# Hybrid decoder layer on 8 cores: the projections' piece ahead of the weighted values in each attention step

## Chip, cores and metric

The kernel runs on one Trainium2 chip as one program on all 8 cores. The metric is device time in microseconds of the slowest core, the median over runs. The cores do not talk to each other: each computes 256 of the 2048 output tokens, and recomputes what it needs of the earlier tokens.

## The reference

One layer of a decoder: a norm and one input projection into four parts, a pooling mixer beside stick-breaking attention, an output projection, then a gated MLP with a causal convolution of width 3. Cut to the part around the change:

```python
h = rmsnorm(x, norm_mix_pre[l])
proj = h @ w_in[l]                      # u_pool, q, k, v
pool_out = multiscale_pool(u_pool, w_pool[l])
...
z = einsum('bhqd,bhkd->bhqk', qi, kf) * scale
log_1m_beta = where(causal, log_sigmoid(-z), 0.0)
stick = cumsum(log_1m_beta, axis=3, reverse=True) - log_1m_beta
a = where(causal, exp(log_sigmoid(z) + stick), 0.0)
attn_out = einsum('bhqk,bhkd->bhqd', a, vf)
...
mix = merged @ w_out[l]
x = x + rmsnorm(mix, norm_mix_post[l])
up = causal_depthwise_conv(rmsnorm(x, norm_ffn_pre[l]) @ w_up[l], conv_w[l], conv_b[l])
x = x + rmsnorm((silu(gate) * val) @ w_down[l], norm_ffn_post[l])
```

Inputs and outputs are float32; d_model is 1024, with 8 attention heads of 64 and sequence 2048.

## The kernel before, in words

Every product is made of three matmuls of split operands (a high part in TensorE's rounded float32, and what it leaves, the low part): `three`, lines 1412 to 1417. ScalarE writes a high part by a copy, VectorE or GpSimd the low part by a subtraction.

**Groups and units.** A core's queries are its own 256 tokens and 2 halo tokens before them. Keys and values come in 8 sub-blocks of 256 tokens, from the core's own (0) backwards to 7. The work of sub-block g on the attention is a group of units (line 85): 4 pairs of heads by 2 blocks of 128 queries, and from g = 1 on one small unit for the halo tokens, third in its group. There are 71 units. A unit needs six stages on four engines:

- TensorE `scores` (L1516): q times k into a bank of z_ps.
- ScalarE `sigmoids` (L650, two activations, L663 and L664), which waits for the scores.
- VectorE `scan` (L974): two running products (L995), one for each head.
- GpSimd `weigh` (L1295): the product with beta (L1310).
- TensorE `turn` (L1545): transposes of the weights into wT_ps (L1561; the halo's L1555). ScalarE `high_weight` (L666) and VectorE `low_weight` (L999; L1008 for a pair) split them out of PSUM into wT.
- TensorE `weigh_values` (L1564): for two units at once, or a halo unit, the weights times the values into one of two banks of o_ps (L1583; the halo's L1574). It waits for `lo_done`, that is for `low_weight` of the unit. VectorE `add_output` (L1011) then adds the bank to o_acc (L1028; the halo's L1019 and L1021).

**Steps.** All engines go through one list of steps (line 106), written (s, j): step (s, j) carries the j-th unit of group s-1 and one piece of the projections of sub-block s. For s = 2 to 6 the pieces are five parts of the values V at j = 0 to 4 (parts of 2, 2, 2, 1 and 1 of the 8 slices of d_model) and the keys K of the four pairs at j = 5 to 8, called K0 to K3 here, with a small product R, the spread of the norm's factors, ahead of K0. For s = 1 there are 8 steps, with V at j = 0 to 3 and keys from j = 4. At s = 7 V takes four parts, the keys stand at j = 4 to 7, and the pooling mixer's first input U0 at j = 8. Then 12 steps of a tail follow (line 121) with the last group's units, the pooling mixer and half of the output projection.

**Order in a step i.** TensorE (L1596): `scores(i)`, `turn(i - 2)`, `weigh_values` of unit i - 3 where it closes a pair or is the halo's, then the projections' piece. VectorE (L1128): first what the piece of step i - 1 left (`low_v` for the values, L937; `take_spread`, L931; `take_k` and `low_k`, L947 and L954), then `scan(i)`, `low_weight(i - 2)`, `add_output` of unit i - 3, then odd work (`spread`, the low parts of the pooling's inputs). ScalarE: what the piece left (`high_v`, L632; `high_k`, L640 and L641), `sigmoids(i)`, `high_weight(i - 2)`, copies of the next inputs, and in steps (3, j) and (5, j), j = 4 to 7, a sum of squares (L620). Each engine runs its list in order.

`weigh_values` falls into the steps j = 4 and 6 of s = 1, and j = 0, 2, 4, 5 (the halo's) and 7 of s = 2 to 7.

**Banks of the projections.** The pieces use the two banks of pj_ps in turn, by `start_use` (L1407): a piece waits until what the bank held before has been taken out. So R waits for `v_done` of the first half of V (its 128 first tokens), K0 for that of the second half, K1 for R, K2 for K0, K3 for K1; the next sub-block's V waits with its first half for K2 and with its second for K3 (`kst_done`, given by `take_k`).

Of the kernel before, what the change touches and what calls it, by code (L numbers as in the profile page):

```python
# [62 lines left out]
def build(nc, a, out):  # L63
# [30 lines left out]
    value_at = {u: v for v, u in enumerate(closing)}  # L94
# [11 lines left out]
    steps = []  # L106
# [3 lines left out]
    for s in range(1, n_sub):  # L110
# [8 lines left out]
        for j, u in enumerate(group):  # L119
            steps.append((s, j, work[j]))  # L120
    tail = [[("U", 1)], [("U", 2)], [("G", 0), ("U", 3)], [("G", 1)], [("G", 2)], [("G", 3)], [("WP", 0)], [("WP", 1), ("WP", 2)],
            [("WP", 3)], [("SSP",), ("WP", 4), ("WP", 5)], [("WP", 6)], [("WP", 7)]]
    for j, work in enumerate(tail):
        steps.append((n_sub, j, work))
    assert len(steps) >= n_units + 3
    for v, u in enumerate(closing):
        if u > last_unit[n_sub - 2]:
            add_step[u + 3 - last_unit[n_sub - 2] - 1] = v
# [43 lines left out]
    with stack:  # L172
# [293 lines left out]
        with nc.Block() as block:  # L466
# [422 lines left out]
            def _(dve):  # L889
# [238 lines left out]
                for i, (s, j, work) in enumerate(steps):  # L1128
# [21 lines left out]
                            halo_queries()  # L1150
                    if 0 <= i - 2 < n_units:
                        low_weight(i - 2)
                    if i - 3 in value_at:
                        add_output(value_at[i - 3])
                    if roots_at(s, j):
                        reciprocals(root_index[roots_at(s, j)[0]])
# [25 lines left out]
                for b in range(kc):  # L1182
# [8 lines left out]
                    elif b in FOLD_AFTER:  # L1191

                        i = FOLD_AFTER.index(b)
# [51 lines left out]
                for j in range(n_ff):  # L1245
# [16 lines left out]
                    if j % 3 == 0 and 0 < j <= 3 * 2 * blocks:  # L1262
                        i = j // 3 - 1
# [142 lines left out]
            def _(pe):  # L1406
# [189 lines left out]
                for i, (s, j, work) in enumerate(steps):  # L1596
                    if i < n_units:
                        scores(i)
                    if 0 <= i - 2 < n_units:
                        turn(i - 2)  # L1600
                    if i - 3 in value_at:
                        weigh_values(value_at[i - 3])
                    for item in work:
                        if item[0] == "V":
                            values_of(item[1], item[2])
                        elif item[0] == "R":
                            spread(item[1])
                        elif item[0] == "K":
                            keys_of(item[1], item[2])
                        elif item[0] == "U":  # L1610
                            pool_input(item[1])
                        elif item[0] == "G":
                            pool_group(item[1])
                        elif item[0] == "SSP":
                            sum_squares(use_of[item], sq4, group_sq)
                        elif item[0] == "WP":
                            out_block(0, item[1])


                def mix_squares(i):  # L1620
# [30 lines left out]
                for j in range(n_ff):  # L1651
# [24 lines left out]
                    if j % 3 == 2 and j < 3 * 2 * blocks:  # L1676

                        i = j // 3
# [107 lines left out]
```

How the kernel before makes its waits and increments, by code:

```python
            @block.sync  # L469
# [1 line left out]
                def load_x(i):  # L471
                    if i >= n_sub * (kc // 2) + 2:
                        sp.wait_ge(xo_lo_done, i - n_sub * (kc // 2) - 1)
                    elif i >= 2:
                        sp.wait_ge(x_lo_done, i - 1)
                    _, _, width, tokens = x_part(i)
                    rows = a["xT"][(i % (kc // 2)) * 2 * P:(i % (kc // 2) + 1) * 2 * P, tokens]
                    sp.dma_start(x_f[i % 2][:, :, 0:width], rows.rearrange("(c p) t -> p c t", p=P)).then_inc(x_in[i % 2], 16)
# [1 line left out]
                def load_w(i):  # L481
                    if i >= W_RING:
                        sp.wait_ge(w_lo_done, i - W_RING + 1)
                    sp.dma_start(w_st[i % W_RING][:, :], a[("w_v", "w_k", "w_q")[i // kc]][i % kc]).then_inc(w_in[i % W_RING], 16)
# [1 line left out]
                def load_u(b):  # L486
                    if b >= 2:
                        sp.wait_ge(wu_lo_done, b - 1)
                    f, _, _ = u_block(b)
                    sp.dma_start(f, a["w_u"][b]).then_inc(wu_in[b % 2], 16)
# [1 line left out]
                def load_rows(i):  # L492
                    if i >= 2:
                        sp.wait_ge(sq_done, i - 1 if i < 4 else i)
                    s, b = divmod(i, blocks)
                    first = ctx - (s + 1) * SUB + b * P
                    sp.dma_start(rows_buffer(i)[:, :], a["x_rows"][first:first + P, :]).then_inc(xn_in[rows_side(i)], 16)
# [49 lines left out]
                sp.wait_ge(a_done, n_q)
                sp.wait_ge(weight_done, n_units)
```

## Time and profile before

| what | value |
|---|---|
| runs | 626.13, 627.87, 628.16 us; median 627.87 |
| profiled execution | 626.56 us, its slowest core (5) spans 624.8 us; the eight spans lie between 617.4 and 624.8 us |
| granted clock | 0.974 of full speed on core 5 over the span |
| busy on core 5 | PE 562.2 us (90%), PEld 522.2 (84%), DVE 440.7 (71%), ACT 369.4 (59%), POOL 223.8 (36%) |
| first step with a unit, first step of the tail | 60.7 us, 333.0 us |
| after the attention | the output projection's second half and the norms to about 447 us, the MLP to the end |

A time in the trace is counted from the span's start on core 5. PE is TensorE's matmuls and PEld its weight loads; the profile counts the two apart, and one instruction of either starts before the one ahead has ended. A view of one engine in order of time shows each instruction's start, its duration, its name as line, operation and tiles, and in brackets how long the engine had been idle before it and what ended that.

### The profile page before, as it was taken

The numbers are of one execution on the slowest core, as the hardware profiler recorded it, in microseconds if no ns is written. First come the engines' busy times: TensorE is split into PE (matmuls) and PEld (weight loads), VectorE is DVE, ScalarE is ACT, GpSimd is POOL, SyncE is SP. The second block draws the span as 40 slices with busy tenths as digits, with TensorE's granted clock in tenths as the row PEclk, the third lists the DMA queues.
The fourth block names the chain that finished last, engine by engine and source line by source line (L and its number), as shares of the span: only waits on it lengthen the run. The fifth ranks groups of instructions, "written<-read, shape, count | busy, mean of one in ns | idle before, by whom it ended". The sixth has DMA issues, their size and how long they took to land.

```text
span 624.8 us, 10774 instructions; the slowest of 8 cores (617.4 to 624.8 us)
## 1 busy us (share of the span) xinstructions
PE 562.2 (90%) x3900; PEld 522.2 (84%) x3900; DVE 440.7 (71%) x730; ACT 369.4 (59%) x685; POOL 223.8 (36%) x334
## 2 busy tenths in 40 slices
PE   3979899999999999999998888845899999999996
PEld 2778698898988989889888888844899999998885
DVE  2466765777667776677678889887898877773444
ACT  4584667556675566755455667553676666663433
POOL 2002344426244362443225754462044433441000
PEclk9998899999999999999998989979899999999999
DMA  5961133102311033120034012623766655553511
GB/s 162 262 231 52 34 120 101 35 2 86 118 35 36 2 97 106 36 71 1 2 105 153 20 61 74 221 99 96 275 209 196 192 182 176 195 174 125 184 58 67
DMA packets 30323, 69.43 MB, mean 111 GB/s; under 512 B 2752, under 2 KB 13248, under 8 KB 30272
## 3 DMA queue, kind: packets, MB, share of 16 engines
q1 hardware_dynamic: 30272, 68.76, 34.5%
q8 instruction: 31, 0.51, 0.3%
q14 instruction: 20, 0.16, 0.1%
HBM read 67.70 MB, written 1.05 MB: 110 GB/s over the span
## 4 chain that ended last, share of the span: by engine, by line
PE 32%; DVE 11%; ACT 3%; issue 2%; DMA 1%; POOL 1%; DVEq 0%; ACTq 0%; POOLq 0%
PE pj_ps L1694 5%; PE z_ps L1694 5%; PE pj_ps L1415 3%; PE pj_ps L1416 3%; PE pj_ps L1417 3%; PE wT_ps L1415 2%; PE wT_ps L1416 2%; PE wT_ps L1417 2%; PE o_ps L1415 2%; PE o_ps L1417 2%; PE o_ps L1416 2%; DVE stick L995 2%; DVE wo_lo L1059 1%; DVE mix L1201 1%; DMA wo_f<-in_w_out 1%
## 5 line engine op out<-in xcount | busy, mean ns | idle before, releaser
L1310 POOL TENSOR_TENSOR weight<-beta,stick 128x512 f32<-128x512 f32 (+2 forms) x71 | 72.6, 1023 | 174.4 <-DVE stick L995 93.4
L995 DVE TENSOR_TENSOR_SCAN stick<-z_ps,carry,beta 128x256 f32<-128x256 f32 (+1 forms) x128 | 86.8, 719 | 21.5 <-ACT z_ps L664 21.1
L1415 PE MATMUL pj_ps<-x_hi,wk_hi 128*128 128x256 f32 x224 | 65.1, 291 | 0.0
L1399 POOL TENSOR_TENSOR f_f<-conv,conv 128x256 f32<-128x256 f32 x22 | 31.5, 1432 | 89.1 <-ACT conv L870 55.0
L1416 PE MATMUL pj_ps<-x_lo,wk_hi 128*128 128x256 f32 x224 | 63.3, 283 | 0.0
L1417 PE MATMUL pj_ps<-x_hi,wk_lo 128*128 128x256 f32 x224 | 63.3, 283 | 0.0
L1415 PE MATMUL pj_ps<-wv_hi,x_hi 128*128 128x512 f32 x128 | 52.9, 414 | 11.3 <-DVE wv_lo L893 11.3
L1293 POOL TENSOR_TENSOR x_lo<-x_f,x_hi 128x512 fp32r<-128x512 f32 (+2 forms) x32 | 38.8, 1213 | 53.9 <-ACT x_hi L600 53.9
L1583 PE MATMUL o_ps<-wT,v_both 128*128 128x256 f32 (+1 forms) x256 | 39.5, 298 | 14.2 <-DVE wT L1008 14.2
L663 ACT ACTIVATE beta<-z_ps 128x512 f32<-128x512 f32 (+1 forms) x64 | 37.4, 584 | 24.0 <-PE z_ps L1542 23.2
L1417 PE MATMUL pj_ps<-wv_hi,x_lo 128*128 128x512 f32 x128 | 51.5, 403 | 0.0
L1416 PE MATMUL pj_ps<-wv_lo,x_hi 128*128 128x512 f32 x128 | 51.4, 401 | 0.0
L1583 PEld LDWEIGHTS o_ps<-wT,v_both 128*128 128x128 f32 x256 | 33.2, 194 | 18.1 <-DVE wT L1008 17.8
L954 DVE TENSOR_TENSOR k_both<-kst,k_both 64x256 fp32r<-64x256 f32 x64 | 26.9, 420 | 28.2 <-ACT k_both L641 27.7
L640 ACT ACTIVATE k_both<-kst 64x256 fp32r<-64x256 f32 x32 | 13.3, 416 | 55.3 <-DVE kst L947 55.3
L805 ACT ACTIVATE up_hi<-up_f 128x1024 fp32r<-128x1024 f32 x30 | 31.7, 1056 | 19.8 <-PE wT_ps L1417 10.9
L1416 PEld LDWEIGHTS pj_ps<-x_lo,wk_hi 128*128 128x128 f32 x224 | 42.9, 192 | 0.0
L1415 PEld LDWEIGHTS pj_ps<-x_hi,wk_hi 128*128 128x128 f32 x224 | 42.9, 191 | 0.1
L1417 PEld LDWEIGHTS pj_ps<-x_hi,wk_lo 128*128 128x128 f32 x224 | 42.9, 191 | 0.0
L1008 DVE TENSOR_TENSOR wT<-wT_ps,wT 128x512 fp32r<-128x512 f32 (+1 forms) x64 | 41.4, 647 | 0.0
L1561 PE MATMUL wT_ps<-const_f,weight 128*128 128x128 f32 x248 | 38.6, 278 | 1.1 <-DVE qst L964 1.1
L1078 DVE TENSOR_TENSOR up_lo<-up_f,up_hi 128x1024 fp32r<-128x1024 f32 x26 | 32.1, 1235 | 8.8 <-ACT up_hi L805 8.6
(296 smaller groups left out, 1873.5 us busy)
## 6 DMA issues: line engine op xcount, KB each, us to landing
up_f<-in_w_up SPq DMA_DIRECT2D x30, 512.0 KB, 4.2
xn<-in_x_rows SPq DMA_DIRECT2D x14, 512.0 KB, 3.4
mix<-in_w_up SPq DMA_DIRECT2D x14, 512.0 KB, 3.9
up_f<-in_w_down SPq DMA_DIRECT2D x14, 512.0 KB, 3.5
x_f<-in_xT SPq DMA_DIRECT2D x24, 256.0 KB, 2.7
wo_f<-in_w_out SPq DMA_DIRECT2D x16, 256.0 KB, 2.9
mix<-in_w_down SPq DMA_DIRECT2D x6, 512.0 KB, 3.4
w_st<-in_w_v SPq DMA_DIRECT2D x8, 256.0 KB, 7.6
```

The costliest lines, as they stand in the source:

```text
L663: act.activation(unit_view(beta[u % 2], u, 0, w), z, ACT.Sigmoid, scale=scale)
L995: last = dve.tensor_tensor_scan(stick[u % 2][rows, e, SUB - w:SUB][:, ::-1], rest[:, ::-1], beta[u % 2][rows, e, 0:w], start, ALU.mult, AL ...
L1008: dve.tensor_tensor(dst[:, :, 0:nb, 1, at], wT_ps[u % 2].rearrange("p (e b q) -> p e b q", e=2, b=blocks)[:, :, 0:nb, :], as_f32(dst[:, :, ...
L1078: dve.tensor_tensor(up_lo[q % 4][:, :, :], staged(q), as_f32(up_hi[q % 4][:, :, :]), ALU.subtract).then_inc(up_rest(q)[0], 1)
L1293: pool.tensor_tensor(lo, x_f[i % 2][:, :, 0:width], as_f32(hi), ALU.subtract).then_inc(x_lo_done, 1)
L1310: pool.tensor_tensor(unit_view(weight[u % 2], u, 0, w), unit_view(beta[u % 2], u, 0, w), unit_view(stick[u % 2], u, SUB - w + 1, w), ALU.m ...
L1415: pe.matmul(bank, w_hi, m_hi, start=first, stop=False)
L1416: pe.matmul(bank, w_hi, m_lo, start=False, stop=False)
L1417: return pe.matmul(bank, w_lo, m_hi, start=False, stop=last)
L1561: m = pe.transpose(wT_ps[u % 2][:, at:at + P], weight[u % 2][:, e, b * P:(b + 1) * P], ident)
L1583: m = pe.matmul(o_ps[v % 2][:, e * SUB + first:(e + 1) * SUB], v_both[g % 2][:, b, 2 * p + e, :, :], slot[:, e * blocks + b, part, first:] ...
L1694: return pe.matmul((pj_all, z_all)[t][:, cs], f[:, k, t * P:(t + 1) * P], down_part(own_w, ring_w, k)[:, cs], start=(k == 0 and x == 0), s ...
```

## The change

In every step ahead of the tail TensorE does the piece of the projections before `weigh_values`, and VectorE runs `add_output` one step later, so that it still finds the bank filled. In the tail the order stays as it was; at the tail's first step both rules apply, so that no sum is left out.

```diff
@@ -123,6 +123,7 @@
     for j, work in enumerate(tail):
         steps.append((n_sub, j, work))
     assert len(steps) >= n_units + 3
+    tail_start = len(steps) - len(tail)
@@ -1150,7 +1151,9 @@
                     if 0 <= i - 2 < n_units:
                         low_weight(i - 2)
-                    if i - 3 in value_at:
+                    if i <= tail_start and i - 4 in value_at:
+                        add_output(value_at[i - 4])
+                    if i >= tail_start and i - 3 in value_at:
                         add_output(value_at[i - 3])
@@ -1598,7 +1601,7 @@
                     if 0 <= i - 2 < n_units:
                         turn(i - 2)
-                    if i - 3 in value_at:
+                    if i >= tail_start and i - 3 in value_at:
                         weigh_values(value_at[i - 3])
                     for item in work:
@@ -1615,6 +1618,8 @@
                         elif item[0] == "WP":
                             out_block(0, item[1])
+                    if i < tail_start and i - 3 in value_at:
+                        weigh_values(value_at[i - 3])
```

Three places show it in the order of the instructions; lines in the changed kernel are 3 higher on TensorE and 1 higher on VectorE.

TensorE in step (3, 4), before: the end of the scores, the halo's transposes, the weighted values (o_ps), the start of V's last part (wv).

```order
L1542 MATMUL z_ps<-k_both,q_lo 128x256
L1555 MATMUL wT_ps<-const_f,weight 128x16 x2
L1583 MATMUL o_ps<-wT,v_both 128x256 x8
L1415 MATMUL pj_ps<-wv_hi,x_hi 128x512
L1416 MATMUL pj_ps<-wv_lo,x_hi 128x512
```

The same step in the changed kernel: V's two halves of three matmuls follow the transposes, and the weighted values stand between them and the next step's scores.

```order
L1558 MATMUL wT_ps<-const_f,weight 128x16 x2
L1418 MATMUL pj_ps<-wv_hi,x_hi 128x512
L1419 MATMUL pj_ps<-wv_lo,x_hi 128x512
L1420 MATMUL pj_ps<-wv_hi,x_lo 128x512
L1418 MATMUL pj_ps<-wv_hi,x_hi 128x512
L1419 MATMUL pj_ps<-wv_lo,x_hi 128x512
L1420 MATMUL pj_ps<-wv_hi,x_lo 128x512
L1586 MATMUL o_ps<-wT,v_both 128x256 x8
L1541 MATMUL z_ps<-k_both,q_hi 128x256
```

TensorE in step (3, 5), before: transposes, the halo's weighted values, R (const_f, rb), the start of K0 (wk).

```order
L1561 MATMUL wT_ps<-const_f,weight 128x128 x4
L1574 MATMUL o_ps<-haloT,v_both 128x4 x16
L1448 MATMUL pj_ps<-const_f,rb 128x128 x2
L1415 MATMUL pj_ps<-x_hi,wk_hi 128x256
L1416 MATMUL pj_ps<-x_lo,wk_hi 128x256
```

In the changed kernel R and K0 come straight behind the transposes, and the halo's sixteen matmuls go behind K0.

```order
L1564 MATMUL wT_ps<-const_f,weight 128x128 x4
L1451 MATMUL pj_ps<-const_f,rb 128x128 x2
L1418 MATMUL pj_ps<-x_hi,wk_hi 128x256
L1419 MATMUL pj_ps<-x_lo,wk_hi 128x256
L1420 MATMUL pj_ps<-x_hi,wk_lo 128x256
```

VectorE from the scan of step (3, 3) to the start of step (3, 6), before: an output sum stands behind the halo's low part in step (3, 4), and the halo's own sums (L1019, L1021) in step (3, 5).

```order
L995 SCALAR_TENSOR_TENSOR stick0<-z_ps,carry,beta0 128x256 x2
L1008 TENSOR_TENSOR wT0<-wT_ps,wT0 128x4x128
L995 SCALAR_TENSOR_TENSOR stick1<-z_ps,carry,beta1 128x256 x2
L1003 TENSOR_TENSOR haloT<-wT_ps,haloT 128x16x2
L1028 TENSOR_TENSOR o_acc<-o_acc,o_ps 128x2x256
L937 SCALAR_TENSOR_TENSOR v_both1<-pj_ps,stat,v_both1 128x8x64 x2
L995 SCALAR_TENSOR_TENSOR stick0<-z_ps,carry,beta0 128x256 x2
L1008 TENSOR_TENSOR wT1<-wT_ps,wT1 128x4x128
L1019 TENSOR_TENSOR o_acc<-o_acc,o_ps 128x8x2
L1021 TENSOR_TENSOR o_acc<-o_acc,o_ps 128x8x2
L931 COPY rstd_b1<-pj_ps 128x256
```

In the changed kernel one sum has come into step (3, 3) from the step before it, the sum of step (3, 4) has gone to step (3, 5), behind V's low parts (L938), and the halo's sums have left for step (3, 6).

```order
L996 SCALAR_TENSOR_TENSOR stick0<-z_ps,carry,beta0 128x256 x2
L1009 TENSOR_TENSOR wT0<-wT_ps,wT0 128x4x128
L1029 TENSOR_TENSOR o_acc<-o_acc,o_ps 128x2x256
L996 SCALAR_TENSOR_TENSOR stick1<-z_ps,carry,beta1 128x256 x2
L1004 TENSOR_TENSOR haloT<-wT_ps,haloT 128x16x2
L938 SCALAR_TENSOR_TENSOR v_both1<-pj_ps,stat,v_both1 128x8x64 x2
L996 SCALAR_TENSOR_TENSOR stick0<-z_ps,carry,beta0 128x256 x2
L1009 TENSOR_TENSOR wT1<-wT_ps,wT1 128x4x128
L1029 TENSOR_TENSOR o_acc<-o_acc,o_ps 128x2x256
L932 COPY rstd_b1<-pj_ps 128x256
L948 TENSOR_TENSOR kst0<-pj_ps,rstd_b1 128x256
```

## Rows read from the trace of the kernel before

**Rows 1.** The waits of TensorE's matmuls, longest total first (total us, times, longest us).

```profile
PE o_ps L1583 <- DVE wT L1008: 14.2, 17, 2.4
```

**Rows 2.** Stretch of one group: PE, PEld, DVE, ACT, POOL busy; granted clock, DMA share, GB/s.

```profile
136.00:175.00 39.00, 37.56 (x270) 35.02 (x270) 27.65 (x52) 25.36 (x50) 16.52 (x32) 1.00 0.25 82
```

**Rows 3.** PEld in order of time: late weight loads of the weighted values.

```profile
79.11 0.99 PEld L1583 LDWEIGHTS o_ps<-wT,v_both 128*128 128x128 f32 x8 [1.22 <-DVE wT L1008]
88.35 0.98 PEld L1583 LDWEIGHTS o_ps<-wT,v_both 128*128 128x128 f32 x8 [0.41 <-DVE wT L1008]
97.44 0.99 PEld L1583 LDWEIGHTS o_ps<-wT,v_both 128*128 128x128 f32 x8 [0.60 <-DVE wT L1008]
114.02 1.00 PEld L1583 LDWEIGHTS o_ps<-wT,v_both 128*128 128x128 f32 x8 [1.00 <-DVE wT L1008]
136.41 0.98 PEld L1583 LDWEIGHTS o_ps<-wT,v_both 128*128 128x128 f32 x8 [0.73 <-DVE wT L1008]
152.74 1.00 PEld L1583 LDWEIGHTS o_ps<-wT,v_both 128*128 128x128 f32 x8 [0.76 <-DVE wT L1008]
...
191.71 1.00 PEld L1583 LDWEIGHTS o_ps<-wT,v_both 128*128 128x128 f32 x8 [0.96 <-DVE wT L1008]
...
291.77 1.01 PEld L1583 LDWEIGHTS o_ps<-wT,v_both 128*128 128x128 f32 x8 [0.73 <-DVE wT L1008]
324.97 1.00 PEld L1583 LDWEIGHTS o_ps<-wT,v_both 128*128 128x128 f32 x8 [1.61 <-DVE wT L1008]
```

**Rows 4.** PE in order of time: steps (3, 4) to (3, 6), the first matmul of each kind.

```profile
153.78 0.39 PE L1415 MATMUL pj_ps<-wv_hi,x_hi 128*128 128x512 f32 x1
...
155.17 0.28 PE L1538 MATMUL z_ps<-k_both,q_hi 128*128 128x256 f32 x1
...
156.00 1.93 PE L1574 MATMUL o_ps<-haloT,v_both 128*128 128x4 f32 x16
157.79 0.69 PE L1448 MATMUL pj_ps<-const_f,rb 128*128 128x128 f32 x4
158.24 0.36 PE L1415 MATMUL pj_ps<-x_hi,wk_hi 128*128 128x256 f32 x1
...
161.19 0.28 PE L1538 MATMUL z_ps<-k_both,q_hi 128*128 128x256 f32 x1
```

**Rows 5.** ACT in order of time: a square and V's high parts in steps (3, 4) and (3, 5).

```profile
152.97 1.07 ACT L620 ACTIVATE xn<-xn 128x1024 f32<-128x1024 f32 x1
153.92 0.20 ACT L620 ACTIVATION_READ_ACCUMULATOR xn<-xn 128x1 f32 x1
154.67 1.39 ACT L632 ACTIVATE v_both<-pj_ps,stat 128x512 fp32r<-128x512 f32 x2 [0.55 <-PE pj_ps L1417]
```

**Rows 6.** DVE in order of time: V's low parts in step (3, 5), K0 in step (3, 6).

```profile
155.39 1.45 DVE L937 SCALAR_TENSOR_TENSOR v_both<-pj_ps,stat,v_both 128x512 fp32r<-128x512 f32 x2 [0.32 <-ACT v_both L632]
...
161.39 0.42 DVE L947 TENSOR_TENSOR kst<-pj_ps,rstd_b 128x256 f32<-128x256 f32 x1 [1.73 <-PE pj_ps L1417]
```

**Rows 7.** DVE in order of time: K1, the output sum and K2, then K3 in step (4, 0).

```profile
165.73 0.42 DVE L947 TENSOR_TENSOR kst<-pj_ps,rstd_b 128x256 f32<-128x256 f32 x1
...
170.07 0.68 DVE L1028 TENSOR_TENSOR o_acc<-o_acc,o_ps 128x512 f32<-128x512 f32 x1
170.66 0.42 DVE L947 TENSOR_TENSOR kst<-pj_ps,rstd_b 128x256 f32<-128x256 f32 x1
...
175.00 0.41 DVE L947 TENSOR_TENSOR kst<-pj_ps,rstd_b 128x256 f32<-128x256 f32 x1
```

**Rows 8.** PE in order of time: step (4, 0), scores and weighted values.

```profile
173.58 0.28 PE L1538 MATMUL z_ps<-k_both,q_hi 128*128 128x256 f32 x1
...
175.13 1.21 PE L1583 MATMUL o_ps<-wT,v_both 128*128 128x256 f32 x8 [0.49 <-DVE wT L1008]
```

**Rows 9.** DVE in order of time: V's low parts of s = 1.

```profile
79.37 1.41 DVE L937 SCALAR_TENSOR_TENSOR v_both<-pj_ps,stat,v_both 128x512 fp32r<-128x512 f32 x2 [0.32 <-ACT v_both L632]
```

**Rows 10.** DVE in order of time: step (7, 7)'s start, without idle time ahead of it.

```profile
326.20 0.41 DVE L947 TENSOR_TENSOR kst<-pj_ps,rstd_b 128x256 f32<-128x256 f32 x1
```

## Prediction

> **What bounds the kernel now.** I read the waits of TensorE first, then its time in order, step by step, with VectorE and ScalarE beside it. TensorE's longest wait in total is the one that the change aims at: the weighted values wait 14.2 us in 17 places for the low part that VectorE writes [rows 1]. In a group of the attention steps TensorE is busy for 37.56 of 39 us at a granted clock of 1.00 (its level of 2.4 GHz), VectorE for 27.65, ScalarE for 25.36 [rows 2]: TensorE sets the pace, and what it idles there is nearly all this wait. The weight loads show where [rows 3]: three times in s = 1 (1.22, 0.41, 0.60 us), then twice in each group, at (s, 4) with 1.00, 0.76 or 0.96 and at (s + 1, 0) with 0.73, and 1.61 in step (7, 7). At (s, 4) there are five, for s = 2 to 6: 1.00, 0.76, 0.96, 0.76, 0.96, together 4.44; at (s, 0), s = 3 to 7, five of 0.73 (first and last shown), 3.65. The tail's waits lie outside the change.
>
> The matmuls' rows show less for the same stall: in step (4, 0) 0.49 [rows 8], where the weight loads show 0.73. Which is the loss? From scores to weighted values it takes 1.55 there (173.58 to 175.13), and 0.83 where nothing waits (155.17 to 156.00 [rows 4]): 0.72. So the weight loads' figure counts. The Trainium skill, in Perfetto Trace Analysis, section Identifying the Most-Contended Engine, says that busy time of matmuls is no good measure, as pipelined instructions look smaller, and that of weight loads is; the trace agrees, and by the matmuls the five would be worth 2.45.
>
> **The change, part by part.** It adds no instruction. Three things move: the weighted values behind the projections' piece, the output sums one step later on VectorE, and with the first the moment at which each piece starts and ends. I follow the times of before, with everything ahead of the place left as it was.
>
> *Step (s, 4): the stall goes, and K0 waits for its bank.* Take s = 3. V's last part can start at 151.98 (152.74 less 0.76) and takes 1.39 (153.78 to 155.17 [rows 4]), to 153.37. The weighted values then find their low part done, as it came at about 152.7, and take 1.04 (152.74 to 153.78). The next scores start at 154.41, 0.76 earlier. Then scores and transposes (0.83), and R could start at 155.24 and K0 0.45 later (157.79 to 158.24), at 155.69. But both need V out of their banks. Before, the halo's weighted values (156.00 to 157.79, 1.79) stood between and covered that; now they come behind K0. VectorE's two low parts ended at 156.84 [rows 6], 2.17 after the high parts began [rows 5]. Those can begin earlier now, but not before ScalarE's square and its sum's read are over, 152.97 + 1.07 and a little, 154.15: 0.52 earlier, so the second bank is free at 156.32. VectorE's list ahead is as long as before, one output sum in and one out, so it is free at 155.07 at the latest (155.39 less its wait of 0.32), which would cost 0.2 more. K0 starts at 156.37 and waits 0.68. With its 2.95 (158.24 to 161.19) and the halo's 1.79 the step ends at 161.11, before at 161.19. Of 0.76 only 0.1 is left. For s = 2, 4 and 6 there is no square, and the stall was 1.00 or 0.96: the high parts can follow V at once, and what then holds is VectorE's scan ahead; I take 0.35 of each. Sum: 2 x 0.1 + 3 x 0.35 = **1.25** of 4.44. Bounds: the whole 4.44, if the bank were free at once, and a loss of 0.44 each, if the low parts stayed at 156.84 (156.89 + 2.95 + 1.79 = 161.63 against 161.19).
>
> *Step (s, 0): the stall goes for good.* Now V goes ahead of the weighted values, and its second half waits for K3 to be taken out of its bank. Before, VectorE took K3 at 175.00 to 175.41 [rows 7], and V's second half would want the bank at 173.58 + 0.83 + 3 x 0.23 (1.39 for six matmuls) = 175.10, a wait of 0.3. But VectorE gets K0 earlier: it took it at 161.39 after 1.73 idle [rows 6], 3.15 after K0's start, and now could at 159.52. K1 then is the limit: scores at 161.11, then 0.83, 2.95 for the key, 0.20 to VectorE (161.19 to 161.39), so 165.1 instead of 165.73. From key to key VectorE takes 4.34 (161.39 to 165.73) and 0.59 more with an output sum (170.07 to 170.66). Both keys that follow together take 9.27 as before (the sum goes from the first to the second), so K3 is taken at 174.4 to 174.8. V wants it at 175.0. All five stalls go: 5 x 0.73 = **3.65**. If K3 were no earlier, 0.3 to 0.4 of each would be left, and the term 1.8.
>
> *s = 1.* K0 started right behind the weighted values, at 80.15. It needs the first half of V, whose low part ends at 79.37 + half of 1.41 = 80.1 [rows 9], so it starts no earlier, and the weighted values' 1.0 now come behind it: 1.0 lost (the 1.22 becomes K0's wait). The stalls of 0.41 and 0.60 go. Sum: **0**, bounds 1.0 either way.
>
> *s = 7.* VectorE works without a gap here but for its turns with ScalarE [rows 10], as the pooling's low parts are added; TensorE's 1.61 shows that it waits for it, and the tail begins with such a wait. The sums only change places in that list. **0**, with one sum (0.59) either way. A start that is earlier is handed on to the end, as what follows waits for VectorE, TensorE and loads that are issued by their counts.
>
> *Queues.* No DMA is issued by a moved step. SP's loads wait for GpSimd's and VectorE's counts, which move with the steps. The two banks of o_ps are added a step after they are filled and wanted two or more steps after, so TensorE does not wait for a sum; the sums themselves (0.68) lie beside its work.
>
> Sum: 1.25 + 3.65 = 4.9 us less. The profiled execution took 626.56, 1.31 under the median, so 621.7 on its scale; on the median's 627.87 less 4.9, **623.0**.
>
> **The rivals.** (1) *The stalls simply vanish.* Then 4.44 + 3.65 + 1.0 (s = 1's 0.41 and 0.60) = 9.1: 618.8. For it: low parts come well before the new place. Against: K0's bank, as above.
>
> (2) *The bubble stays and changes its name.* The two banks of the projections are the scarce thing: what was a wait for the low part is a wait for V at K0 and for K3 at V. With a small loss at (s, 4) and half of (s, 0) left, it gives back all but 1 or so: 627. For it: in step (3, 5) the old cover of 1.79 is gone, and K3 has 0.2 to spare. The Trainium skill speaks for this one: Perfetto Trace Analysis, Optimization Strategy, says that one gap that repeats on the engine that should be saturated can mean that SBUF or PSUM has no room for the next tile. By it reordering buys nothing, 627.9; here the named wait is for data, not for a bank, and only behind the change would it be for a bank.
>
> (3) *Slower: V's low parts come late.* Place: step (s, 5). The output sum moved into step (s, 3), 0.59, and ScalarE's square push V's low parts past 156.84. From there on each 0.1 costs 0.1 in front of K0, and, as K1 and K3 slip too, the same again at (s, 0). It decides at about 157.2: 0.8 lost in front of K0 and nothing won at (s, 0), five times: 4 us, 631.9. For it: VectorE's margin ahead of V's low parts is thin. Against: they waited 0.32 for ScalarE [rows 6], and V ends earlier.
>
> (4) *The change does not do what it says.* The order shows that it does; what remains is that another wait stood behind the named one: no change.
>
> **How the numbers follow.** My forecast has 0.58, rival 1 0.12, rival 2 0.20, rival 3 0.08, rival 4 0.02. The forecast's own bounds (K3 late, 1.8 instead of 3.65, up to 2 at (s, 4)) give 621.5 to 626; the range reaches to rival 1 and most of rival 2: 618.8 to 627.3. About 0.3%, 1.9 us, is what a measurement of this kernel can tell from no change. Faster by more: the forecast and rival 1, 0.70. Within: rivals 2 and 4, 0.21. Slower: rival 3, and a little of 2, 0.09.
>
> **What would show it.** Right: no wait of the weighted values for the low part before the tail but few tenths; a new wait of R or K0 for V's low parts, some 0.5 to 0.8 us in each of six groups and above 1 in s = 1; V's first matmuls at (s, 0) without a wait; a group about 1 us shorter; the tail's first step about 5 us earlier and all behind it moved by the same. Wrong: no wait at K0 (rival 1); waits for K3 at V, or a group as long as before (rivals 2 and 3); a tail that takes back what the groups gave.

## The result, and the profile after

The changed kernel takes 621.09 us (median of 4 runs, 620.23 the fastest) where the kernel before takes 627.58 on the same chip: a ratio of 0.990, with a 95% interval from 0.9874 to 0.9926, so 4.6 to 7.9 us less. One of the four runs was slow (665.07 us, with cores 0 to 3 at a granted clock of 0.82 to 0.86); the medians here and in the table below take such runs in, the ratios and their intervals leave them out. A second set of runs gave 622.45 against 628.30, 0.9908 (0.9889 to 0.9927). The profiled execution took 621.74 us, 4.8 less than that of before; its slowest core is 4, with a span of 619.9 us. The forecast was 4.9 us less.

First the waits of TensorE (total us, times, longest us), the matmuls' row and then that of the weight loads. What is left of [rows 1] lies in the tail; the new wait that repeats is R's, for V's low parts:

```profile
PE o_ps L1586 <- DVE wT L1009: 5.2, 4, 2.4
...
PEld pj_ps L1451 <- DVE v_both L938: 2.1, 6, 0.6
```

The late weight loads in order of time, which answer to [rows 3]. None of the weighted values is late before 331.17, in the tail. In their place stand K0 of s = 1 with 1.27 us, R in each group from s = 2 to 7, with 0.34, 0.27, 0.32, 0.27, 0.32 (s = 6, not shown) and 0.63, and U0 in step (7, 8) with 0.72, for the low part of its input, which VectorE writes:

```profile
79.38 0.29 PEld L1418 LDWEIGHTS pj_ps<-x_hi,wk_hi 128*128 128x128 f32 x1 [1.27 <-DVE v_both L938]
117.38 0.52 PEld L1451 LDWEIGHTS pj_ps<-const_f,rb 128*128 128x128 f32 x4 [0.34 <-DVE v_both L938]
155.08 0.52 PEld L1451 LDWEIGHTS pj_ps<-const_f,rb 128*128 128x128 f32 x4 [0.27 <-DVE v_both L938]
192.80 0.52 PEld L1451 LDWEIGHTS pj_ps<-const_f,rb 128*128 128x128 f32 x4 [0.32 <-DVE v_both L938]
230.47 0.52 PEld L1451 LDWEIGHTS pj_ps<-const_f,rb 128*128 128x128 f32 x4 [0.27 <-DVE v_both L938]
...
304.33 0.52 PEld L1451 LDWEIGHTS pj_ps<-const_f,rb 128*128 128x128 f32 x4 [0.63 <-DVE v_both L938]
326.84 0.19 PEld L1418 LDWEIGHTS pj_ps<-xo_hi,wu_hi 128*128 128x128 f32 x1 [0.72 <-DVE xo_lo L907]
331.17 1.00 PEld L1586 LDWEIGHTS o_ps<-wT,v_both 128*128 128x128 f32 x8 [2.63 <-DVE wT L1009]
```

TensorE in order of time from step (3, 4) to (3, 6), the rows that answer to [rows 4]: V's last part, weighted values, scores, R, K0, the halo's weighted values, scores.

```profile
151.55 0.50 PE L1418 MATMUL pj_ps<-wv_hi,x_hi 128*128 128x512 f32 x1
...
153.04 1.10 PE L1586 MATMUL o_ps<-wT,v_both 128*128 128x256 f32 x8
153.98 0.28 PE L1541 MATMUL z_ps<-k_both,q_hi 128*128 128x256 f32 x1
...
155.08 0.71 PE L1451 MATMUL pj_ps<-const_f,rb 128*128 128x128 f32 x4
155.74 0.39 PE L1418 MATMUL pj_ps<-x_hi,wk_hi 128*128 128x256 f32 x1
...
158.71 1.84 PE L1577 MATMUL o_ps<-haloT,v_both 128*128 128x4 f32 x16
160.41 0.36 PE L1541 MATMUL z_ps<-k_both,q_hi 128*128 128x256 f32 x1
```

The scores of step (3, 4) start at 151.22 before and at 150.76 here, so 0.46 is added to compare. K0 starts at 156.20 on that scale (forecast 156.37), the scores of (3, 6) at 160.87, 0.32 ahead of the 161.19 of before (forecast 0.1).

ScalarE and VectorE in the same steps, against [rows 5, 6]: the square, V's high parts, then VectorE's moved sum, the scan and V's low parts.

```profile
152.51 1.06 ACT L621 ACTIVATE xn<-xn 128x1024 f32<-128x1024 f32 x1
153.56 1.26 ACT L633 ACTIVATE v_both<-pj_ps,stat 128x512 fp32r<-128x512 f32 x2
...
152.15 0.68 DVE L1029 TENSOR_TENSOR o_acc<-o_acc,o_ps 128x512 f32<-128x512 f32 x1
152.74 1.39 DVE L996 TENSOR_TENSOR_SCAN stick<-z_ps,carry,beta 128x256 f32<-128x256 f32 x2
...
154.28 1.41 DVE L938 SCALAR_TENSOR_TENSOR v_both<-pj_ps,stat,v_both 128x512 fp32r<-128x512 f32 x2
```

V's high parts no longer wait for TensorE (0.55 in [rows 5]); they follow the square without a gap, and the low parts end at 155.69, 156.15 on the scale of before, which the forecast had at 156.32.

K0 and K3 on VectorE, for [rows 6, 7], and step (4, 0) on TensorE, for [rows 8]: scores, V's first matmul, weighted values, next scores.

```profile
158.91 0.42 DVE L948 TENSOR_TENSOR kst<-pj_ps,rstd_b 128x256 f32<-128x256 f32 x1 [0.18 <-PE pj_ps L1420]
...
173.75 0.42 DVE L948 TENSOR_TENSOR kst<-pj_ps,rstd_b 128x256 f32<-128x256 f32 x1
...
172.77 0.28 PE L1541 MATMUL z_ps<-k_both,q_hi 128*128 128x256 f32 x1
...
173.60 0.48 PE L1418 MATMUL pj_ps<-wv_hi,x_hi 128*128 128x512 f32 x1
...
176.44 1.10 PE L1586 MATMUL o_ps<-wT,v_both 128*128 128x256 f32 x8
177.38 0.28 PE L1541 MATMUL z_ps<-k_both,q_hi 128*128 128x256 f32 x1
```

K3 is taken from 173.75 to 174.17 (0.42), and V's second half, 0.69 behind the first (three matmuls of 0.23), would begin at 174.29: 0.1 to spare, and no wait on this core. Of the 40 such places on the eight cores (s = 3 to 7) V waits for K3 in one, 0.46 at (4, 0) on core 2. From scores to scores the step takes 4.61 (172.77 to 177.38), before 5.36 (173.58 to 178.94).

One group from scores to scores, for [rows 2] (columns as there; its stretch of 39.00 us is a little longer than the group, which took 38.72, from 134.86 to 173.58):

```profile
135.09:172.77 37.68, 37.65 (x272) 35.05 (x271) 27.85 (x51) 25.14 (x50) 16.23 (x31) 1.00 0.26 84
```

To compare kernels I took the start of each step's scores on all eight cores and the median over the cores. Up to the first step with a unit the profiles differ by up to 2.6 us between one execution and another (medians of 57.0 to 59.6 us), whatever the kernel, and s = 1 by 2 us between the cores of one; from (3, 0) on the cores agree within a few tenths. The columns are us from (1, 0) to (3, 0), from (3, 0) to (4, 0) and (4, 0) to (5, 0), and from (3, 0) to the tail's first step; the last two columns are what the runs gave:

| kernel | (1, 0)-(3, 0) | s = 3 | s = 4 | (3, 0)-tail | median, us | ratio to before (95%) |
|---|---|---|---|---|---|---|
| before | 74.9 | 38.75 | 38.94 | 198.1 | 627.6 to 629.2 | |
| the change | 75.7 | 37.67 | 37.76 | 192.7 | 621.09 | 0.9900 (0.9874 to 0.9926) |
| e1_halo_ahead | 74.3 | 37.99 | 37.97 | 194.5 | 623.64 | 0.9917 (0.9890 to 0.9945) |
| e2_only_s0 | 75.0 | 38.43 | 38.63 | 196.6 | 625.44 | 0.9964 (0.9945 to 0.9983) |
| e3_only_s4_s5 | 74.2 | 37.98 | 37.64 | 193.6 | 623.93 | 0.9928 (0.9893 to 0.9962) |
| e4_sums_only | 75.4 | 38.48 | 38.69 | 196.6 | 627.61 | 0.9986 (0.9966 to 1.0005) |
| e5_halves | 73.9 | 37.36 | 37.36 | 191.4 | 621.59 | 0.9891 (0.9867 to 0.9914) |
| e6_s1_as_before | 75.1 | 37.66 | 37.76 | 192.7 | 622.90 | 0.9911 (0.9883 to 0.9939) |
| e7_squares_later | 75.2 | 37.51 | 37.72 | 192.3 | 622.97 | 0.9913 (0.9888 to 0.9938) |
| e8_order_only | 76.6 | 39.37 | 39.37 | 203.0 | 633.97 | 1.0092 (1.0071 to 1.0114) |
| f1_between | 73.6 | 37.21 | 37.21 | 190.7 | 619.45 | 0.9853 (0.9828 to 0.9878) |
| f2_sum_later | 75.2 | 37.53 | 37.55 | 193.7 | 620.69 | 0.9878 (0.9858 to 0.9898) |
| f3_change_again | 75.6 | 37.67 | 37.73 | 192.9 | 622.45 | 0.9908 (0.9889 to 0.9927) |

The change wins 5.4 us from (3, 0) to the tail and loses 0.8 before it. From the tail's first step to the end it takes 289.4 us, 289.3 before: what the groups win is handed on whole. Differences of a microsecond between medians of different sets are not told apart here; the groups' columns are.

### The profile page after: what moved, and what is told of

Same layout as the page of the kernel before. It is cut to its first block, busy times and chain, and to the rows that moved or that the text cites. A ratio compares the mean times of both kernels' runs of the same rounds, so it can differ in the third digit from the quotient of the medians.

```text
span 619.9 us, 10774 instructions; the slowest of 8 cores (611.7 to 619.9 us)
## 1 busy us (share of the span) xinstructions
PE 565.9 (91%) x3900; PEld 527.0 (85%) x3900; DVE 439.7 (71%) x730; ACT 369.2 (60%) x685; POOL 224.3 (36%) x334
## 4 chain that ended last, share of the span: by engine, by line
PE 32%; DVE 10%; issue 3%; ACT 3%; POOL 2%; DVEq 0%; ACTq 0%; POOLq 0%
PE pj_ps L1699 5%; PE z_ps L1699 5%; PE pj_ps L1418 3%; PE pj_ps L1420 3%; PE pj_ps L1419 3%; PE wT_ps L1418 2%; PE wT_ps L1420 2%; PE wT_ps L1419 2%; PE o_ps L1418 2%; PE o_ps L1420 2%; PE o_ps L1419 2%; DVE stick L996 2%; POOL mixp L1369 1%; DVE mix L1204 1%; DVE xo_lo L907 1%
## 5 line engine op out<-in xcount | busy, mean ns | idle before, releaser
L1418 PE MATMUL pj_ps<-x_hi,wk_hi 128*128 128x256 f32 x224 | 66.6, 297 | 0.9 <-DVE v_both L938 0.9
L1586 PE MATMUL o_ps<-wT,v_both 128*128 128x256 f32 (+1 forms) x256 | 36.2, 284 | 5.2 <-DVE wT L1009 5.2
```

The costliest lines, as they stand in the source:

```text
L1418: pe.matmul(bank, w_hi, m_hi, start=first, stop=False)
L1586: m = pe.matmul(o_ps[v % 2][:, e * SUB + first:(e + 1) * SUB], v_both[g % 2][:, b, 2 * p + e, :, :], slot[:, e * blocks + b, part, first:] ...
```

## The experiments

My theory: the gain has two parts, the stall at (s, 4) and that at (s, 0), and both banks of the projections decide how much of each is kept. The rivals: the stalls simply vanish, or one part does it all, or the sums do it. In most experiments one function says where the weighted values go last; the rest is as in the change, but in e2 and e3 only the sums of the weighted values that go last come a step later.

```diff
+    def values_last(i):
+        s, j, work = steps[i]
+        return i < tail_start and (...)
...
-                    if i >= tail_start and i - 3 in value_at:
+                    if not values_last(i) and i - 3 in value_at:
                         weigh_values(value_at[i - 3])
```

**e1_halo_ahead.** The halo's values stay ahead of R and K0 (and K0 of s = 1 behind the values), so that they cover V's low parts as before.

```diff
+        return i < tail_start and (work[0][0] != 'R' and not (work[0][0] == 'K' and work[0][2] == 0))
```

> As the changed kernel, but where the piece begins with R or K0 (steps (s, 5), (7, 4) and K0 of s = 1) the weighted values stand ahead of it as before; all output sums stay one step late. Theory of the prediction (R and K0 wait for V's low parts, and the halo's 1.79 us cover that wait): the wait of R or K0 for v_both goes, the whole stall of (s, 4) is won, but K0 is no longer early, so V's second half in step (s+1, 0) waits 0.2 to 0.4 for K3. A group takes about 0.3 less than the changed kernel's 37.7 us, 37.4, s = 1 about 1 less; in all 2 to 2.5 us under the changed kernel. Rival (the gain comes from K0's early start alone): the stall of 0.73 comes back whole at (s+1, 0) as a wait for kst, a group takes 37.7 or more, no gain over the changed kernel beyond s = 1's.

A group took 37.98 us, on the side of the rival. R no longer waits, but V's first matmuls wait for K3's take-out, in the weight loads:

```profile
98.02 0.19 PEld L1422 LDWEIGHTS pj_ps<-wv_hi,x_hi 128*128 128x128 f32 x1 [1.53 <-DVE kst L952]
136.00 0.19 PEld L1422 LDWEIGHTS pj_ps<-wv_hi,x_hi 128*128 128x128 f32 x1 [0.97 <-DVE kst L952]
173.97 0.19 PEld L1422 LDWEIGHTS pj_ps<-wv_hi,x_hi 128*128 128x128 f32 x1 [0.95 <-DVE kst L952]
```

With K0 late by the halo's 1.8, all keys are late. So in the change it is K0's earlier start that pays for (s, 0): the cover given up at (s, 5) buys more behind it than it costs.

**e2_only_s0.** The values go last at (s, 0) alone, and only the sums of those are made a step later.

```diff
+        return i < tail_start and (s >= 2 and j == 0)
```

> Only in steps (s, 0) for s = 2 to 7 do the weighted values go behind the piece (their output sum then comes a step later); all else as before. Theory (what cures (s, 0) is that K0 comes early by the moved halo, and the order there only trades the stall for K3's bank): V's second half waits 0.3 to 0.4 for kst, a group is 0.3 to 0.45 shorter than before's 38.8, in all 1.7 to 2.3 us under before. Rival (the order in step (s, 0) itself is the cure): the group is 0.73 shorter, no wait for kst, 3.7 us under before.

The groups won 0.32 and 0.31. The stall at (s, 4) is whole, and V waits for K3, by 0.55 (0.57 in the group shown) where the prediction had 0.3 to 0.4 for K3 unmoved:

```profile
139.44 0.19 PEld L1422 LDWEIGHTS pj_ps<-wv_hi,x_hi 128*128 128x128 f32 x1 [0.57 <-DVE kst L952]
155.15 1.00 PEld L1590 LDWEIGHTS o_ps<-wT,v_both 128*128 128x128 f32 x8 [0.76 <-DVE wT L1013]
```

**e3_only_s4_s5.** The other part alone, for s = 2 to 6.

```diff
+        return i < tail_start and (2 <= s and work[0] in [('V', s, len(value_parts[s]) - 1), ('R', s)] and s < n_sub - 1)
```

> Only in steps (s, 4) and (s, 5) for s = 2 to 6 do the weighted values go behind the piece (with their sums a step later); (s, 0) stays as before. Theory: R and K0 wait for V's low parts as in the changed kernel (0.1 to 0.35 a group won there), and as K0 is early and VectorE is ahead through the keys by 0.6, the stall of 0.73 in (s+1, 0) shrinks to 0.1 to 0.2 although nothing is moved there: a group is 0.6 to 0.9 shorter than before's 38.8, 3 to 4.5 us in all. Rival: the stall of 0.73 stays, a group is 0.1 to 0.35 shorter, 1.3 us in all.

It won 0.77 in the group s = 3 and 1.30 in s = 4, at the upper end and past it: moved alone, (s, 4) and (s, 5) also shorten the stall at (s, 0) from 0.73 to 0.33, on this core to 0.64 once (weighted values; R of step (3, 5) between them). By the medians of the cores step (s, 0) takes 0.40 less than before in every group:

```profile
134.09 1.00 PEld L1590 LDWEIGHTS o_ps<-wT,v_both 128*128 128x128 f32 x8 [0.33 <-DVE wT L1013]
153.27 0.52 PEld L1455 LDWEIGHTS pj_ps<-const_f,rb 128*128 128x128 f32 x4 [0.26 <-DVE v_both L942]
172.37 1.01 PEld L1590 LDWEIGHTS o_ps<-wT,v_both 128*128 128x128 f32 x8 [0.64 <-DVE wT L1013]
```

In s = 3 the parts add up (0.32 and 0.77 alone, 1.08 in the change). In s = 4 this part alone wins more than the change (1.30 against 1.18), as R has no wait in e3's even groups: the sum of (s, 2) stays in its step there, so VectorE's list ahead of V's low parts is one sum (0.59) shorter, and the steps (4, 4) and (4, 5) take 9.31 against the change's 9.71. Over both groups this part alone wins 2.07 of the change's 2.26.

**e4_sums_only.** TensorE's order as before; only VectorE's sums come a step later.

```diff
+        return i < tail_start and (False)
```

> TensorE's order as before; only the output sums come one step later on VectorE. Theory: nobody waits for the sums, VectorE's list is as long as before: within 0.3% of before, a group 38.8 us give or take 0.2, the same stalls of the weighted values. Rival (the sums' place matters, as a sum no longer stands between a low part and K3's take-out, or pushes V's low parts): the stall in (s, 0) or (s, 4) changes by 0.3 to 0.6 and a group with it.

A miss: 0.27 and 0.25 less in the two groups. The stall at (s, 4) is the same, that at (s, 0) is 0.44 in place of 0.73:

```profile
154.62 1.00 PEld L1590 LDWEIGHTS o_ps<-wT,v_both 128*128 128x128 f32 x8 [0.76 <-DVE wT L1013]
176.72 1.01 PEld L1590 LDWEIGHTS o_ps<-wT,v_both 128*128 128x128 f32 x8 [0.44 <-DVE wT L1013]
```

VectorE's rows show why. Before, a sum stood ahead of K2's take-out [rows 7], and the low part that step (4, 0) waits for began at 174.42, 0.84 behind the scores at 173.58:

```profile
174.42 0.66 DVE L1008 TENSOR_TENSOR wT<-wT_ps,wT 128x512 fp32r<-128x512 f32 x1
```

Here K2 follows the low part of (3, 7) at once, and the low part in question begins at 176.01, 0.55 behind the scores at 175.46:

```profile
171.68 0.67 DVE L1013 TENSOR_TENSOR wT<-wT_ps,wT 128x512 fp32r<-128x512 f32 x1
172.26 0.42 DVE L952 TENSOR_TENSOR kst<-pj_ps,rstd_b 128x256 f32<-128x256 f32 x1
...
176.01 0.67 DVE L1013 TENSOR_TENSOR wT<-wT_ps,wT 128x512 fp32r<-128x512 f32 x1
```

So the sums by themselves take 0.29 off the stall at (s, 0). In the change that 0.29 is not won twice, as the whole stall goes there.

**e8_order_only.** The counterpart: TensorE's order as in the change, VectorE's sums where they were.

```diff
-                    if i <= tail_start and i - 4 in value_at:
-                        add_output(value_at[i - 4])
-                    if i >= tail_start and i - 3 in value_at:
+                    if i - 3 in value_at:
                         add_output(value_at[i - 3])
```

> Only TensorE's order is changed; VectorE's sum of a unit stays in its step, so VectorE waits there until the weighted values, now last, are done, with what it does next queued behind. Theory (the sums had to move too): the sum of step (s, 4) ends about 1.3 us after the next scores' start and V's low parts come behind it, 0.4 to 0.5 later than in the change, so R waits 0.7 to 0.8 in place of 0.3; the sum of (s, 7) holds K2 and with it K3 back by about 0.6 to 1.0, so V waits for K3 at (s + 1, 0) by 0.5 or so. A group of 38.3 to 38.8, most of the gain gone. Rival (VectorE has slack enough): 37.7 to 37.9 as in the change.

Slower than before by 0.9%, with groups of 39.37: more than the whole gain is lost, and more than I expected. R waits 0.77, as expected, but V waits 1.30 for K3 (weight loads):

```profile
160.42 0.52 PEld L1449 LDWEIGHTS pj_ps<-const_f,rb 128*128 128x128 f32 x4 [0.77 <-DVE v_both L938]
180.80 0.19 PEld L1416 LDWEIGHTS pj_ps<-wv_hi,x_hi 128*128 128x128 f32 x1 [1.30 <-DVE kst L948]
```

I had named the sum of (s, 7); the rows of VectorE show that of the halo in (s, 5). It waits 3.02 for weighted values that now come behind K0, and R's and K0's take-outs stand behind it:

```profile
165.93 0.17 DVE L1020 TENSOR_TENSOR o_acc<-o_acc,o_ps 128x16 f32<-128x16 f32 x1 [3.02 <-PE o_ps L1575]
...
166.23 0.42 DVE L932 COPY rstd_b<-pj_ps 128x256 f32<-128x256 f32 x1
166.73 0.42 DVE L948 TENSOR_TENSOR kst<-pj_ps,rstd_b 128x256 f32<-128x256 f32 x1
```

The scores of (3, 6) start at 165.75 there, so K0 is taken 1.0 behind them, in the change 1.5 ahead of them (158.91 and 160.41). The two lists had to move together.

**e5_halves.** e1's order, and V's first part does one half after the other, so that K3's bank is wanted later.

```diff
-                    for k in range(*value_parts[s][part]):
+                    slices = range(*value_parts[s][part])
+                    order = [(k, b) for b in range(blocks) for k in slices] if s >= 2 and part == 0 else [(k, b) for k in slices for b in range(blocks)]
+                    for k, b in order:
...
-                        for b in range(blocks):
```

> The halo stays ahead of K0 and K0 of s = 1 behind the values, as in the run with the halo ahead, where each group took 37.98 us and V's first matmuls at (s, 0) waited 0.95 us for K3 (by the weight loads). New: V's first part does its two halves one after the other (for s = 2 and up), so the half that needs K3's bank begins 3 x 0.23 = 0.69 us later. Theory (the wait is for the one bank that K3 holds, so only the second half needs it): the wait falls to about 0.26, a group to 37.3 us, and the steps from 9 to 62 to about 223 us (227.1 in the run with the halo ahead, 225.9 in the change). Rival (the first half waits as well, for K2, or V's low parts come as late as before and the time goes elsewhere): the group stays at 37.7 to 38.0.

As the theory has it: 37.36 us in every group, and a wait of 0.33 (its releaser is not named) in place of 0.95:

```profile
175.68 0.19 PEld L1422 LDWEIGHTS pj_ps<-wv_hi,x_hi 128*128 128x128 f32 x1 [0.33 <-issue]
```

**f1_between.** As e5, and at (s, 0), s = 2 and up, the weighted values stand between the two halves of V's first part.

```diff
+                    between = values_last(i) and i - 3 in value_at and work[0][0] == "V" and work[0][2] == 0
+                    if between:
+                        values_of(s, 0, [0])
                         weigh_values(value_at[i - 3])
                     for item in work:
                         if item[0] == "V":
-                            values_of(item[1], item[2])
+                            values_of(item[1], item[2], [1] if between else range(blocks))
...
-                    if i < tail_start and i - 3 in value_at:
+                    if values_last(i) and not between and i - 3 in value_at:
                         weigh_values(value_at[i - 3])
```

> As the run with V's halves one after the other, but in steps (s, 0), s = 2 and up, the weighted values stand between the two halves of V's first part: they cover the wait for K3, and the first half (1.39 us) covers their own wait for the low part. Theory: the 0.33 us that V's first part still waited goes, a group takes 37.03 to 37.1 us (37.36 there, 37.7 in the change), the steps from 17 to 62 take 189.8 (191.4 there, 192.7 in the change, 198.1 before), and the whole 1.5 to 3.5 us less than the change. Rival (the 0.33 is no wait for K3: the time comes back as a wait elsewhere, for the scores' bank or the low part): the group stays at 37.3.

On the core profiled no weight load waits any more from s = 2 to (7, 7); on others some do in s = 2, by 0.30 to 2.51 us. A group takes 37.21, between theory and rival: the wait of 0.33 is gone, the time fell by 0.15. At 619.45 us it is the fastest of all, 0.9853 of before; the change in the same set took 622.45, and the two intervals don't overlap.

**e7_squares_later.** ScalarE's squares of s = 3 and 5 come a step later, to see whether they hold V's low parts.

```diff
-            return [2 * (s + 1) + j - 4] if s % 2 == 1 and s < n_sub - 1 and 4 <= j < 8 else []
+            return [2 * (s + 1) + j - 4 - (s > 1)] if s % 2 == 1 and s < n_sub - 1 and 4 + (s > 1) <= j < 8 + (s > 1) else []
```

> As the change, but in s = 3 and 5 ScalarE's sums of squares come one step later, so that none stands ahead of V's high parts in step (s, 5). If the square holds V's low parts in the odd groups, as the prediction has it, R's wait there falls and the two odd groups (s = 3 and 5) get 0.2 to 0.3 us shorter, 37.4 in place of 37.67. Rival (VectorE's own list, scan ahead of the low parts, holds them, as its rows show no idle time ahead of V's low parts): the odd groups stay at 37.67 within 0.1.

The odd groups take 37.51 in place of 37.67, the even ones stay. R has no wait left in s = 3 and 5, and 0.31 to 0.33 in s = 2, 4 and 6. So the square held V's parts in the odd groups, as the prediction had it, though VectorE's row shows no idle time ahead of the low parts; the price was half of what I expected.

**f2_sum_later.** As e7, and the sum of step (s, 3) is made in (s, 5), behind V's low parts, so that VectorE's list ahead of them is 0.59 shorter.

```diff
+                    if 2 <= s < n_sub and j == 5:
+                        add_output(value_at[i - 6])
-                    if i <= tail_start and i - 4 in value_at:
+                    if i <= tail_start and i - 4 in value_at and not (2 <= s < n_sub and j == 3):
```

> As the run with the squares one step later, and in s = 2 to 7 VectorE's sum that stood ahead of the scan of step (s, 4) is made in step (s, 5), behind V's low parts. With the squares later the odd groups had no wait of R left (37.51 us), the even ones had 0.32 (37.73). Theory (in the even groups VectorE's list, the sum of 0.59 and the scan, holds V's low parts): R's wait goes there too and the even groups get about 0.15 to 0.3 us shorter, 37.4 to 37.6; the odd ones stay at 37.5. Rival (ScalarE's high parts, or V's matmuls themselves, hold them): the even groups stay at 37.73. Against a gain: two sums in step (s, 5) bring K0's take-out 0.4 us later, and with it K3's; then V would wait for K3 at (s + 1, 0).

The even groups fell from 37.72 to 37.55, and R waits in no group from 2 to 6: there VectorE's list held it, as the prediction had it. What stood against a gain came too. At (4, 0) V waits 0.24 for K3, and in s = 7 the halo's values wait 1.22, so the steps from (3, 0) to the tail are 1.0 longer than in the change. Its median, 620.69, doesn't show that: from the tail's first step on it is 1.7 shorter (287.7), as the tail's first stall gets smaller (2.63 in the change, 0.87 here):

```profile
174.37 0.19 PEld L1420 LDWEIGHTS pj_ps<-wv_hi,x_hi 128*128 128x128 f32 x1 [0.24 <-DVE kst L948]
...
313.11 2.33 PEld L1579 LDWEIGHTS o_ps<-haloT,v_both 128*128 128x128 f32 x16 [1.22 <-DVE wT L1009]
332.24 1.01 PEld L1588 LDWEIGHTS o_ps<-wT,v_both 128*128 128x128 f32 x8 [0.87 <-DVE wT L1009]
```

**e6_s1_as_before.** The values go last for s = 2 and up only.

```diff
+        return i < tail_start and (s >= 2)
```

> As the change, but in s = 1 TensorE's order is that of before. Theory (K0 of s = 1 waits for V's low parts and the weighted values then come behind it, a loss of 1.0 us at the step from 4 to 5): that step takes 7.6 us again (8.6 in the change), the steps from 4 to 17 together 58.0 to 58.1 (59.1 in the change), and the groups of 9 steps behind 37.7 as in the change; in all about 1 us less than the change. Rival (what s = 1 loses is given back by a later wait for x or for the weights): the steps from 4 to 17 take 59 as in the change.

Inconclusive. The steps from (1, 0) to (3, 0) took 75.1 us, between the change's 75.7 and the 74.9 of before, and the step from (1, 4) to (1, 5), which was to be 7.6 again, between 6.1 and 9.0 on the eight cores, 8.3 in the median. The instructions of that step are those of e5 and f1, where the median is 6.1, so a median of eight cores doesn't settle what their order costs here. The whole can't be told from the change. My sum of 58.0 was wrong too: it was read from runs in which (2, 0) to (3, 0) also had another order.

The step goes with the granted clock. Core 1 before and after, from the scores of (1, 4) on, columns as in [rows 2]:

```profile
73.20:75.00 1.80, 1.74 (x8) 1.74 (x9) 1.80 (x5) 1.19 (x4) 1.74 (x3) 0.50 0.46 141
75.00:76.40 1.40, 1.40 (x8) 1.40 (x8) 1.20 (x3) 0.63 (x1) 1.32 (x3) 0.50 0.79 305
76.40:78.60 2.20, 2.20 (x20) 2.20 (x19) 0.00 (x0) 0.98 (x2) 1.51 (x5) 0.97 0.12 48
```

```profile
70.80:73.70 2.90, 1.99 (x8) 1.59 (x8) 2.90 (x7) 2.18 (x5) 2.67 (x5) 0.50 0.07 24
73.70:75.00 1.30, 1.28 (x6) 1.28 (x7) 1.30 (x3) 0.45 (x2) 1.30 (x3) 0.50 0.79 233
75.00:77.00 2.00, 2.00 (x11) 2.00 (x11) 0.41 (x2) 0.63 (x1) 1.74 (x6) 0.50 0.67 238
```

Before, TensorE had waited 2.52 us for the scan and 0.98 for the low part, and the clock was at 0.50 (1.2 of 2.4 GHz) from 73.2 to 76.4; in the change it waited 2.55 and 0.86 (for V's low parts) and stood at 0.50 from 70.8 to 77.0. The step took 7.55 and 8.17 us.

**f3_change_again.** The change once more, beside f1 and f2; no edit.

> The change itself, with nothing altered, on the chip and beside the runs of the kernel before that the other two of this set are compared with: 0.987 to 0.993 of the kernel before, with groups of 37.67 and 37.76 us and 192.7 us from step 17 to 62.

It agrees: groups of 37.67 and 37.73, 192.9 us, 0.9908. How thin K3's margin is shows here: in four of the 40 places at (s, 0), s = 3 to 7, V waits for it, by 0.26 to 0.73; core 7, the slowest:

```profile
248.14 0.19 PEld L1418 LDWEIGHTS pj_ps<-wv_hi,x_hi 128*128 128x128 f32 x1 [0.26 <-DVE kst L948]
```

## Why the prediction was right, and where it was off

**The bound.** TensorE's late low parts were the loss, and the weight loads gave its size: [rows 8] show 0.49 on the matmuls and [rows 3] 0.73 on the loads; step (4, 0) got 0.75 us shorter. The Trainium skill, Perfetto Trace Analysis, section Identifying the Most-Contended Engine, calls the matmuls' busy share a poor measure of how close TensorE is to its limit and takes, beside the share of the peak rate reached, the busy share of the weight loads. The trace points the same way for idle time: 0.49 on the matmuls, 0.73 on the loads, 0.75 won.

**(s, 4): right in kind, under-sized.** The stall goes, and R or K0 waits for V's low parts: six such waits, shown. They are shorter than the 0.5 to 0.8 that were to show it: R waits 0.27 to 0.34 in five groups and 0.63 in s = 7. In s = 3 K0 starts 0.51 later than it could have without a wait (156.20 against the forecast's 155.69), where 0.68 was forecast. The forecast kept 0.1 in odd and 0.35 in even groups. From the scores of (s, 4) to those of (s, 6) it took 9.97 before (151.22 to 161.19) and takes 9.65 (150.76 to 160.41), so 0.32 is kept in s = 3; in s = 4 the same steps took 10.17 (189.99 to 200.16) and take 9.69 (188.44 to 198.13), 0.48. Over the five it makes 2 x 0.32 + 3 x 0.48 = 2.1, where 1.25 was forecast. In s = 3, 0.17 of the difference is that V's low parts end earlier than forecast and K0 with them (156.20 for 156.37), and 0.09 that the halo takes 1.70 (158.71 to 160.41) where I took 1.79. The wait also has another name: R's, for the first half of V, and K0 follows it. The causes named were the right ones: the square in odd groups (e7), VectorE's list in even ones (f2).

**(s, 0): right, with less to spare.** Five stalls went. K0 is taken 2.02 earlier by the trace (158.91 + 0.46 against 161.39; the forecast had 159.52), and K3 is out 0.1 before V wants its bank, where 0.2 was forecast; that is so little that V waits for K3 in one place of 40 in one profile of the change and in four in the other (f3). e1 and e2 show that it hangs on this: with K0 late V waits 0.95 or 0.55. What the prediction didn't see: 0.29 of the 0.73 would have gone by the sums alone (e4), and 0.40 by (s, 4) and (s, 5) alone (e3).

**s = 1: wrong.** The forecast was 0: 1.0 lost as the values come behind K0, 0.41 and 0.60 won. By the medians over the cores (1, 4) got 1.0 longer (7.6 to 8.6; K0 waits 1.27 in the values' place), (1, 5) to (2, 0) took 12.7 before and after, and (2, 0) got 0.26 shorter: 0.8 lost, within the bounds of 1.0 either way. The 0.60 that I read at (2, 0) lies between no wait and 1.57 on the other cores; in the change four of the eight wait there for K3, by 0.56 to 1.71.

The 1.0 mixes two things, as the profiles of all runs show. At one clock the change's order makes the step about 0.6 longer, not 1.0, as K0 starts earlier than the forecast had it (2.85 behind the step's scores on core 7 of f3, 3.26 on core 5 before, both at 1.00). With the order of before at (1, 4) the step takes 6.1 or 6.2 where the granted clock stays at 1.00 and 7.6 where its mean is 0.77 or 0.78, with the change's order 6.7 (one core) and 8.0 to 8.3 (at 0.79). And fewer cores stay at 1.00: 27 of 64 with the order of before (before, e1 to e6, f1), 1 of 32 with the change's (the change, e7, f2, f3). That the order causes the lower clock is not shown, only that the two go together.

A wait like the 0.41 that I read from core 5 is found before on two of the eight cores, those whose (1, 4) ran at 1.00 (13.1 and 14.0 from (1, 5) to (2, 0), 12.7 on the other six); in the change no core ran at 1.00 there, and nothing was left to win. In e1, e5 and f1, with the order of before at (1, 4) and the change's at (1, 6), the cores at 1.00 take 12.7 as well, so there the gain came. The step that failed is reading s = 1, and (2, 0) behind it, from one core.

**s = 7, queues.** The forecast was 0. From (7, 4) to the tail it takes 24.75 us, before 24.94: up to (7, 8) 0.85 is won (20.03 for 20.88), and with U0's wait of 0.72 for VectorE 0.66 of it is lost again. The tail and all behind it take the same as before.

**The sum.** 3.7 at (s, 0), 2.1 at (s, 4), 0.2 in s = 7, less 0.8 in s = 1: 5.2, against 4.9 forecast and 4.8 between the two profiled executions. The terms are medians over the cores, which need not add up exactly, and the time is that of the slowest. That the total fits so well is in part luck: the terms (s, 4) and s = 1 are off by 0.85 and 0.8 in opposite directions. The medians say 6.5 and 5.8; 4.8 lies inside both intervals.

**The rivals.** Rival 1, stalls that vanish, would have had groups of 37.3 and no wait of R; in the change R waits 0.3 and the groups take 37.7, and f1 reached 37.2 by giving each wait another cover. Rival 2 is true of a part: the new waits are waits for a bank, and in e1 they take back 0.95 of every group. The Trainium skill (Perfetto Trace Analysis, section Optimization Strategy) says that one gap that repeats on the engine that should be busy can mean that SBUF or PSUM lacks room for the next tile. In e1 the trace agrees, as the wait that repeats is for K3's bank; but it was not so before the change, where the wait was for a low part, and order alone removed it: in f1 the same two banks leave no wait from s = 3 to (7, 7). Rival 3 came true when VectorE's list was left as it was (e8, 39.37 a group), by the halo's sum in (s, 5) and not the one in (s, 3).

## What to carry to other kernels

Where an engine's list is reordered to cover one wait, write down what the moved piece itself covered, and move the consumer's list on the other engine in the same step: half of this change is 0.9% slower, the whole 1% faster. What pays may lie half a group later: here the piece that started earlier (K0) paid by the bank it freed at (s + 1, 0). Work that needs nothing new (weighted values, half of V) paid most here exactly between two uses of a scarce bank, as in f1.

## What the runs showed of the hardware that was not expected

The step from (1, 4) to (1, 5) takes 6.1 us on cores whose granted clock stays at 1.00 in it, 7.6 where its mean is 0.77 or 0.78, and 8.7 at 0.61, with the same instructions in the same order (before, eight cores in one execution); in the change it takes 8.2 to 9.3 at 0.60 to 0.79. The level goes with the waits of TensorE, which differ from core to core: over the eight runs with the order of before at (1, 4), the scores of that step had waited under 1.0 us for the scan on all 27 cores at 1.00, and 2.5 on 35 of the 37 others. Before, core 4 is one of the first kind: its clock stood at 0.50 ahead of the step, from 65.7 to 69.0, and at 1.00 from 71.97 to 78.07. A sum of durations read from one core misses this.
